# A hybrid RWKV-7 and mLSTM layer on eight cores: order of the sample group's head pairs, and two buffers for the mLSTM state

### What does this kernel compute?

```python
def rwkv7_mix(r, k, v, wl, al, S0, ...):
    def step(S, inp):
        rt, dt, kt, vt, kkt, at = inp
        sk = jnp.einsum('bhij,bhj->bhi', S, kkt)
        S = (S * dt[:, :, None, :]
             - sk[..., :, None] * (kkt * at)[..., None, :]
             + vt[..., :, None] * kt[..., None, :])
        return S, jnp.einsum('bhij,bhj->bhi', S, rt)

def mlstm_chunkwise(q, k, v, i_pre, logf, C0, n0, m0):
    def step(carry, inp):
        ...
        s = jnp.einsum('bhtd,bhsd->bhts', qc, kc) * w_ts
        num = (jnp.einsum('bhts,bhsd->bhtd', s, vc)
               + w_in[..., None] * jnp.einsum('bhij,bhtj->bhti', C, qc))
        den = jnp.sum(s, axis=-1) + w_in * jnp.einsum('bhj,bhtj->bht', n, qc)
        h = num / jnp.maximum(jnp.abs(den), jnp.exp(-m_t))[..., None]
        ...
        C_new = dec[..., None, None] * C + jnp.einsum('bhs,bhsi,bhsj->bhij', ws, vc, kc)
        n_new = dec[..., None] * n + jnp.einsum('bhs,bhsj->bhj', ws, kc)
        return (C_new, n_new, m_new), h
```

### What was edited?

C gets a second buffer (Hs_odd, in the memory of the weight ring), and its load for pair hp + 1 is asked for at the start of pair hp. n of all pairs comes in with one transfer ahead of the first C. The decay product nd moves from m7 to m2, where n0 is read. GpSimd no longer copies the transposed N (NMp): level 0 of r6 reads it from ATb. GpSimd's order in a pair was copy, casts, Hn, mw, D, mb, mkk, casts; it becomes D (right after KS), mb, mkk, casts, Hn, mw, casts. The load of the next S is asked for after r9's second half instead of r5. The order of a pair is written out in place of the even merge.

```diff
--- before.py
+++ after.py
@@ -350,7 +350,7 @@
 
     ring = Place(k.nc, k.wf_at)
     k.Hr = Box()
-    k.Hr.in_, k.Hr.H0, k.Hr.D, k.Hr.out = ring("HsR", (128, 16, 64)), ring("H0R", (128, 16, 64)), ring("DR", (128, 16, 64)), ring("HoR", (128, 16, 64))
+    k.Hr.in_, k.Hr.H0, k.Hr.D, k.Hr.out, Hs_odd = (ring(n, (128, 16, 64)) for n in ("HsR", "H0R", "DR", "HoR", "HsC"))
     assert ring.at <= k.wf_at + NF * 4096
     k.idh, k.rowmb = sb("idh", (128, 64)), sb("rowmb", (128, 16), BF16)
     s.PhiT, s.yT = sb("PhiT", (128, 16, 64)), sb("yT", (128, 128))
@@ -359,7 +359,8 @@
     s.hnd, s.st16 = sb("hnd", (128, 2, 65)), sb("st16", (128, 16))
     k.SETS = [s]
     k.twb, k.Vt, k.bon = sb("f_tw", (128, 128)), sb("Vt", (128, 512), MX), sb("bon", (128, 8))
-    k.Hs_in, k.H0s, k.Hn, k.Ho = sb("Hs_in", (128, 16, 64)), sb("H0s", (128, 16, 64)), sb("Hn", (128, 16, 64)), sb("Ho", (128, 16, 64))
+    Hs_even, k.H0s, k.Hn, k.Ho = sb("Hs_in", (128, 16, 64)), sb("H0s", (128, 16, 64)), sb("Hn", (128, 16, 64)), sb("Ho", (128, 16, 64))
+    k.Hs_in = [Hs_even, Hs_odd]
     k.GTx = k.Ho[:].rearrange("p s j -> p (s j)").rearrange("p (k t) -> p k t", t=128)
     k.st8, k.st8b = sb("st8", (128, 8, 4)), sb("st8b", (128, 8, 4))
     k.g8 = {n: sb("g_" + n, (8, 128)) for n in ("sp", "Bn", "a", "M", "t")}
@@ -370,7 +371,7 @@
     k.rtmp = k.PSs[:, 0:4, :]
     k.vext = sb("vext", (128, 8, 65), MX)
     k.Hb, k.oT = k.OB[:].rearrange("p (h i) -> p h i", i=64), sb("oT", (128, 8, 128), BF16)
-    k.SGa, k.MGb, k.mgT = k.Hs_in[:].rearrange("p s j -> p (s j)"), sb("MGb", (128, 1024), BF16), sb("mgT", (128, 8, 128), BF16)
+    k.SGa, k.MGb, k.mgT = Hs_even[:].rearrange("p s j -> p (s j)"), sb("MGb", (128, 1024), BF16), sb("mgT", (128, 8, 128), BF16)
     k.hTf2 = k.hTf[:].rearrange("p k t -> p (k t)")
     k.xo, k.yt = k.XY[:, 0:1024], k.XY[:, 1024:2048]
 
@@ -616,20 +617,21 @@
 def pe_S_r6(k, hp, lev):
     pe, m, RA, RV, s = k.pe, k.m, k.RA, k.RV, k.SETS[0]
     cur, xc = (s.NM[lev % 2], s.X[lev % 2])
+    curT = [cur[:, 1, e, :] if lev else s.ATb[:, e, 0:128] for e in range(2)]
     pe.wait_ge(*RV.emptied("X", 0, hp, lev))
     if lev:
         pe.wait_ge(*RA.emptied("NM", 0, hp, lev))
     else:
-        pe.wait_ge(*m.at("NMp", 0, hp))
+        pe.wait_ge(*RV.emptied("ATb", 0, hp))
     pa = RV.fill(pe, "X", 0, hp, lev + 1)[:, 0, :]
     for e in range(2):
-        i = mm(pe, pa[:, 128 * e:128 * e + 128], cur[:, 1, e, :], xc[:, 128 * e:128 * e + 128])
+        i = mm(pe, pa[:, 128 * e:128 * e + 128], curT[e], xc[:, 128 * e:128 * e + 128])
     i.then_inc(RV.full, 1)
     if lev < 2:
         pp4 = RA.fill(pe, "NM", 0, hp, lev + 1).rearrange("p (a e c) -> p a e c", a=2, e=2)
         for e in range(2):
-            mm(pe, pp4[:, 0, e, :], cur[:, 1, e, :], cur[:, 0, e, :])
-            i = mm(pe, pp4[:, 1, e, :], cur[:, 0, e, :], cur[:, 1, e, :])
+            mm(pe, pp4[:, 0, e, :], curT[e], cur[:, 0, e, :])
+            i = mm(pe, pp4[:, 1, e, :], cur[:, 0, e, :], curT[e])
         i.then_inc(RA.full, 1)
 
 
@@ -767,16 +769,16 @@
 
 def pe_S_m2(k, hp):
     pe, m, RV = k.pe, k.m, k.RV
-    pe.wait_ge(*m.at("n0", hp))
+    pe.wait_ge(*m.at("n0"))
     pb = RV.fill(pe, "n0", hp)[:, 0, :]
-    mm(pe, pb[:, 0:16], k.XY[0:16, 1024:1152], k.ident[0:16, 0:16]).then_inc(RV.full, 1)
+    mm(pe, pb[:, 0:16], k.XY[0:16, 1024 + 128 * hp:1152 + 128 * hp], k.ident[0:16, 0:16]).then_inc(RV.full, 1)
 
 
 def pe_S_m3(k, hp, s0):
     pe, RV = k.pe, k.RV
-    pe.wait_ge(*k.m.at("st_inC", hp))
+    pe.wait_ge(*k.m.at(f"st_inC{hp % 2}", hp))
     pp = RV.fill(pe, "Ct0", hp, s0)
-    pe_per_seq(k, [pp[:, e, :] for e in range(2)], s0, lambda q, sl: k.Hs_in[sl, q, :], lambda q, sl: k.ident[sl, sl], 64).then_inc(RV.full, 1)
+    pe_per_seq(k, [pp[:, e, :] for e in range(2)], s0, lambda q, sl: k.Hs_in[hp % 2][sl, q, :], lambda q, sl: k.ident[sl, sl], 64).then_inc(RV.full, 1)
 
 
 def pe_S_m4(k, hp):
@@ -822,7 +824,7 @@
     pe, m, RV = k.pe, k.m, k.RV
     pe.wait_ge(*m.at("nn", hp))
     pb = RV.fill(pe)[:, 0, :]
-    mm(pe, pb[0:16, 0:128], k.XY[:, 1200:1216], k.ident[:]).then_inc(RV.full, 1)
+    mm(pe, pb[0:16, 0:128], k.XY[:, 1700:1716], k.ident[:]).then_inc(RV.full, 1)
 
 
 def pe_tail(k):
@@ -1454,6 +1456,7 @@
     cp(v, k.qf[:], k.QK[:, hp, :]).then_inc(*V.put())
     v.wait_ge(*V.last)
     tt(v, k.qn[:].rearrange("p (s u) -> p s u", u=8), k.qf[:].rearrange("p (s u) -> p s u", u=8), k.n0T[:].unsqueeze(2).to_broadcast([128, 16, 8]), ALU.mult).then_inc(*V.put())
+    tt(v, k.nd[:], k.n0T[:], k.decsel[:, :, hp], ALU.mult).then_inc(*V.put("nd", hp))
 
 
 def dve_S_m3(k, hp, s0):
@@ -1504,10 +1507,9 @@
 
 def dve_S_m7(k, hp):
     v, m, V, RV = k.dve, k.m, k.V, k.RV
-    tt(v, k.nd[:], k.n0T[:], k.decsel[:, :, hp], ALU.mult).then_inc(*V.put())
     pb = RV.take(v)[:, 0, :]
-    v.wait_ge(*V.last)
-    tt(v, k.XY[:, 1200:1216], k.nd[:], pb[:, 0:16], ALU.add).then_inc(*V.frees(RV))
+    v.wait_ge(*m.at("nd", hp))
+    tt(v, k.XY[:, 1700:1716], k.nd[:], pb[:, 0:16], ALU.add).then_inc(*V.frees(RV))
     v.wait_ge(*V.last)
     v.memset(k.st8b[:, 0, 3:4], 0.0).then_inc(*V.put("nn", hp))
 
@@ -1572,21 +1574,18 @@
     pool_casts(k, 20)
 
 
-def pool_S_r4(k, hp):
-    g, m, G, RV, s = k.gps, k.m, k.G, k.RV, k.SETS[0]
-    g.wait_ge(*RV.emptied("ATb", 0, hp))
-    cp(g, s.NM[0][:, 1, :, :], s.ATb[:, :, 0:128]).then_inc(*G.put("NMp", 0, hp))
-    if hp < 3:
-        pool_casts(k, (23, 29, 34)[hp])
-
-
-def pool_S_r8k(k, hp):
-
-    g, m, G, RA, s = k.gps, k.m, k.G, k.RA, k.SETS[0]
+def pool_S_r3b(k, hp):
+
+    g, m, G, s = k.gps, k.m, k.G, k.SETS[0]
     g.wait_ge(*m.at("KS", 0, hp))
     if hp:
         g.wait_ge(*m.at("PhiT", hp - 1))
     tt(g, k.Hr.D[:], k.idh[:].unsqueeze(1).to_broadcast([128, 16, 64]), s.pLt[:, 0:16].unsqueeze(2).to_broadcast([128, 16, 64]), ALU.mult).then_inc(*G.put("D", hp))
+
+
+def pool_S_r8k(k, hp):
+
+    g, m, G, RA, s = k.gps, k.m, k.G, k.RA, k.SETS[0]
     g.wait_ge(*RA.emptied("KBt", 0, hp))
     if hp:
         g.wait_ge(*RA.filled("Sn", hp - 1, 8, 1))
@@ -1594,7 +1593,7 @@
     tt(g, s.mb[:], b_.unsqueeze(2).to_broadcast([128, 2, 16, 64]), k.cs["rowms"][:].unsqueeze(1).unsqueeze(3).to_broadcast([128, 2, 16, 64]), ALU.mult).then_inc(*G.put("mb", hp))
     tt(g, s.mkk[:], k_.unsqueeze(2).to_broadcast([128, 2, 16, 64]), k.cs["rowms"][:].unsqueeze(1).unsqueeze(3).to_broadcast([128, 2, 16, 64]), ALU.mult).then_inc(*G.put("mkk", hp))
     if hp < 3:
-        pool_casts(k, (26, 32, 36)[hp])
+        pool_casts(k, (23, 29, 34)[hp])
 
 
 def pool_S_tap(k, j):
@@ -1609,14 +1608,16 @@
 
     g, m, G, RV, s = k.gps, k.m, k.G, k.RV, k.SETS[0]
     if s0:
-        g.wait_ge(*m.at("st_inC", hp))
+        g.wait_ge(*m.at(f"st_inC{hp % 2}", hp))
         g.wait_ge(*m.at("gtok", 0))
         if hp:
             g.wait_ge(*m.at("st_newC", hp - 1))
-        tt(g, k.Hn[:], k.Hs_in[:], k.decsel[:, :, hp:hp + 1].to_broadcast([128, 16, 64]), ALU.mult).then_inc(*G.put("Cd", hp))
+        tt(g, k.Hn[:], k.Hs_in[hp % 2][:], k.decsel[:, :, hp:hp + 1].to_broadcast([128, 16, 64]), ALU.mult).then_inc(*G.put("Cd", hp))
         g.wait_ge(*m.at("kw", hp))
         w_ = s.kw[:].rearrange("p (e j) -> p e j", e=2)
         tt(g, k.mw[:], w_.unsqueeze(2).to_broadcast([128, 2, 16, 64]), k.cs["rowms"][:].unsqueeze(1).unsqueeze(3).to_broadcast([128, 2, 16, 64]), ALU.mult).then_inc(*G.put("mw", hp))
+        if hp < 3:
+            pool_casts(k, (26, 32, 36)[hp])
 
 
 
@@ -1658,16 +1659,14 @@
 def sp_S_state(k, what, hp):
 
     sp, m = k.nc.sync, k.m
-    if hp:
-        sp.wait_ge(*(k.RA.filled("H0", hp - 1, 8, 1) if what == "S" else k.RV.filled("Ct0", hp - 1, 8)))
-        if what == "C":
-            sp.wait_ge(*m.at("Cd", hp - 1))
-    dst, src = (k.Hr.in_, k.S0) if what == "S" else (k.Hs_in, k.C0)
+    if what == "S" and hp:
+        sp.wait_ge(*k.RA.filled("H0", hp - 1, 8, 1))
+    if what == "C" and hp > 1:
+        sp.wait_ge(*k.RV.filled("Ct0", hp - 2, 8))
+        sp.wait_ge(*m.at("Cd", hp - 2))
+    dst, src = (k.Hr.in_, k.S0) if what == "S" else (k.Hs_in[hp % 2], k.C0)
     for e in range(2):
-        sp.dma_start(out=dst[sl_(e), :, :], in_=src[:, 2 * hp + e, :, :].rearrange('s i j -> i s j')).then_inc(*m.dma('st_in' + what, hp))
-    if what == "C":
-        sp.wait_ge(*(k.RV.filled("n0", hp - 1) if hp else m.at("sso")))
-        sp.dma_start(out=k.XY[0:16, 1024:1152], in_=k.n0.rearrange('s h j -> s (h j)')[:, hp * 128:(hp + 1) * 128]).then_inc(*m.dma('n0', hp))
+        sp.dma_start(out=dst[sl_(e), :, :], in_=src[:, 2 * hp + e, :, :].rearrange('s i j -> i s j')).then_inc(*m.dma('st_inS' if what == 'S' else f'st_inC{hp % 2}', hp))
 
 
 def sp_S_stored(k, what, hp):
@@ -1710,6 +1709,8 @@
     sp.wait_ge(*m.at('mT8', 0))
     sp.dma_start(out=k.sm_o.rearrange('s h -> h s'), in_=k.mT8[:, 0:16], allow_slow_non_contiguous=True).then_inc(*m.dma('pout'))
     sp.wait_ge(*k.RV.filled("cvs", 2))
+    sp.wait_ge(*m.at("sso"))
```

(28 more changed lines are left out.)

### What did one profiled run look like?

One profiled execution on the slowest core, in us unless ns is written; L12 is line 12 of the kernel. 1 busy time (PEld: TensorE's weight loads), 2 busy tenths in 40 slices (PEclk: granted clock), 3 DMA queues, 4 the chain that ended last, 5 costly groups with the idle time before them and its releaser, 6 DMA issues.

```text
span 1345.8 us, 38951 instructions; the slowest of 8 cores (1328.9 to 1345.8 us)
## 1 busy us (share of the span) xinstructions
PE 1077.1 (80%) x16232; PEld 886.0 (66%) x16232; DVE 960.8 (71%) x1904; ACT 752.2 (56%) x1567; POOL 208.2 (15%) x323
## 2 busy tenths in 40 slices
PE   7794177655836278899999999999999998989976
PEld 7793165544623257678778777777778876867855
DVE  0010154567461288999999999999999998999974
ACT  1000012212321397887877877878868878767552
POOL 0001022254120001112102011110201200200200
PEclk9976596666667589899999999999999999988989
DMA  8989943897515446246577567568658646737655
GB/s 228 201 202 188 137 135 48 127 119 118 142 33 156 151 165 205 88 145 219 153 229 232 176 206 252 167 188 260 189 160 265 191 141 228 224 113 216 212 172 192
DMA packets 134795, 234.50 MB, mean 174 GB/s; under 512 B 43002, under 2 KB 44347, under 8 KB 134060
## 3 DMA queue, kind: packets, MB, share of 16 engines
q1 hardware_dynamic: 130720, 210.68, 50.5%
q0 software_dynamic: 1152, 18.12, 11.0%
q10 hardware_dynamic: 2748, 3.21, 1.0%
HBM read 236.37 MB, written 31.85 MB: 199 GB/s over the span
## 4 chain that ended last, share of the span: by engine, by line
PE 45%; DVE 25%; DMA 13%; ACT 9%; issue 5%; SPq 2%; POOL 1%; DVEq 0%; ACTq 0%
PE pv L168 28%; PE pa L168 16%; DMA sb_wr<-wblk 5%; DMA sb_stg<-wblk 3%; DVE sb_acc L139 2%; DVE sb_nd L133 2%; DMA sb_wf<-w_ada 2%; SPq L1667 2%; ACT L154 1%; DVE sb_gt L139 1%; ACT sb_junk L154 1%; DMA y<-sb_xp 1%; DVE sb_xp L139 1%; DVE sb_TT L133 1%; DVE sb_PTp L139 1%
## 5 line engine op out<-in xcount | busy, mean ns | idle before, releaser
L168 PE MATMUL pv<-sb_hTp,sb_wr 128*128 128x256 bf16 x1984 | 241.0, 277 | 6.4 <-DMA sb_wr<-wblk 3.0
L168 PEld LDWEIGHTS pv<-sb_hTp,sb_wr 128*128 128x128 bf16 x1984 | 192.0, 99 | 39.2 <-issue 5.4
L168 PE MATMUL pa<-sb_hTp,sb_wr 128*128 128x256 bf16 x1152 | 140.2, 277 | 9.6 <-DMA sb_wr<-wblk 7.2
L168 PEld LDWEIGHTS pa<-sb_hTp,sb_wr 128*128 128x128 bf16 x1152 | 110.1, 99 | 29.5 <-issue 5.3
L139 DVE SCALAR_TENSOR_TENSOR sb_acc<-sb_QKr,sb_pconv,sb_acc 128x256 f32<-128x256 f32 x192 | 101.2, 568 | 3.6 <-ACT sb_acc L154 0.2
L168 PE MATMUL pv<-sb_sT,sb_wf 128*128 128x17 f32 x384 | 79.2, 366 | 8.9 <-DMA sb_wf<-w_ada 8.4
L168 PEld LDWEIGHTS pv<-sb_sT,sb_wf 128*128 128x128 f32 x384 | 79.1, 321 | 9.1 <-DMA sb_wf<-w_ada 8.5
L154 ACT ACT_TABLE_LOAD x62 | 79.5, 1283 | 2.7 <-PEq L3164 1.1
L133 DVE TENSOR_TENSOR sb_TT<-sb_TT,pv 128x256 bf16<-128x256 bf16 x128 | 54.0, 422 | 14.3 <-PE pv L168 1.1
L154 ACT ACTIVATE sb_NN<-pa 128x512 bf16<-128x512 f32 (+1 forms) x110 | 58.3, 543 | 4.4 <-PE pa L168 4.4
L133 POOL TENSOR_TENSOR sb_Hm<-sb_Ht,sb_pLt 128x260 f32<-128x260 f32 x32 | 25.7, 802 | 223.9 <-DVE sb_Hp L133 223.9
(11 more groups left out here) (559 smaller groups left out, 2880.1 us busy)
## 6 DMA issues: line engine op xcount, KB each, us to landing
sb_wr<-wblk SPq DMA_DIRECT2D x272, 512.0 KB, 4.8
wblk<-wblk_in POOLq DMA_DIRECT2D x34, 512.0 KB, 13.4
sb_stg<-wblk SPq DMA_DIRECT2D x34, 512.0 KB, 8.3
sb_wf<-w_ada SPq DMA_DIRECT2D x24, 512.0 KB, 8.9
sb_xh<-xall SPq DMA_DIRECT2D x16, 512.0 KB, 5.7
sb_xp<-xall SPq DMA_DIRECT2D x16, 512.0 KB, 4.2
y<-sb_xp SPq DMA_DIRECT2D x16, 512.0 KB, 3.4
sb_HsR<-S SPq DMA_DIRECT2D x8, 256.0 KB, 17.3
```

Source lines behind the costliest of these rows:

```text
L168: return self.carry(self.h.matmul(out, **kw))
```

### How fast was the old version?

| | |
|---|---|
| time, median of 3 | 1345.25 us (1342.59 to 1346.63) |
| profiled execution, its own time | 1346.89 us |
| its span, slowest of 8 cores (core 5) | 1345.8 us |
| spans of all cores | 1328.9 to 1345.8 us |
| busy, PE / PEld / DVE / ACT / POOL | 80% / 66% / 71% / 56% / 15% |
| 213 to 391 us (the four head pairs) | PE 117.47, DVE 105.76, ACT 44.15, POOL 67.24 us busy; granted clock 0.62 |
| 391 to 450 us (the tail) | PE 23.07, DVE 23.28 us busy |
| 450 to 1345 us (the prompt) | PE 800.12, DVE 795.03 us busy; granted clock 0.96 |

### What happened to the run time?

The kernel now needs 1.1% less time.

| | before | after |
|---|---|---|
| median of 6 | 1347.41 us | 1332.76 us |
| ratio after / before | | 0.9892 (95%: 0.9871 to 0.9913) |
| span of the profiled execution, slowest core | 1345.8 us | 1330.2 us |
| median span of the 8 cores | 1337.8 us | 1319.6 us |
| until VectorE has decsel ("gates"), median | 211.1 us | 212.0 us |

The last four rows are the same four stretches of all eight cores, cut at three instructions: VectorE's first copy to decsel, its first reduction behind the pairs, and the first load of the prompt. The kernel is 1.1% faster, 14.6 us, and the median core shows where: 19.2 us in the pairs, 2.4 in the tail, nothing in the prompt. The ratio is one of fast executions; one of the six before, at 1378.11 us, was a slow one.

What follows compares the result with a forecast made beforehand. Neither engine full: chains of short TensorE and VectorE steps bound the head pairs, with VectorE waiting for GpSimd's masks. Gain 29 + 2.5 + 1.6 - 3 - 4 is 26, less about 2, 24 us; predicted 1321 us, range 1309 to 1335.

Steps and rivals of the forecast that it cites:

- That nd is a wait and not work, and ends with GpSimd's run: Head pairs, VectorE: nd's 6.44, 10.78 and 10.15 us in three pairs are waiting for GpSimd's unbroken run of masks.
- 6, 9, 9 and 5 us from the four pairs, 29 in all: Pairs 0 to 3: the new-state product starts 6, about 9, about 9 and 5 us earlier, 29 us together.
- 2.51 us for n goes, 2 to 3 us come for C in pair 0: Transfers: the 2.51 us wait for n goes; the first C load, asked for before r4, costs 2 to 3 us.
- The copy of N, 0.4 us a pair: GpSimd in the head pairs: its copy of N, now gone, gives 0.4 us a pair, 1.6 in the sum.
- The 2-column operations still meet mw, 4 us in all: VectorE, mLSTM output: its small operations still meet mw, about 1 us a pair, mostly beside the path; 4 subtracted.
- The transfers crowd each other, 2 us: Head pairs: the loads of S and C crowd each other; about 2 us subtracted for the denser transfers.
- All of it reaches the end: Tail and prompt start only after the samples, so nearly all of the gain should reach the kernel's end.
- The strongest case against: Pairs: stall only moves to the output's operations, TensorE waits at each pair's head for S and C; about 1352 us; slower 0.03.

### Why the kernel got faster, and why by less than predicted

**The main cause.** VectorE stood still. Small VectorE operations whose inputs both lie in SBUF waited while GpSimd worked through its masks (mw, D, mb, mkk, 12.6 us without a gap): on the slowest core the 128x16 product nd took 6.4, 10.8 and 10.2 us in the first three pairs, and two operations on a 2-column tile 5.5 us in the fourth; all eight cores show the same, 33.4 us in the median. After the change nd runs before GpSimd begins (0.18 us) and the masks are done before the 2-column operations come; the four head pairs of the median core fell from 175.2 to 156.0 us. With nd moved alone they took 163.0 us and the kernel was 0.9893 of before, with GpSimd's order changed alone 162.3 us and 0.9911. It got faster by less than the forecast 24 us because the written order took back 12.7 us of the 31.9 us that the rest of the change gave in the pairs, and 14.6 of the 19.2 us that were left reached the slowest core.

The Trainium skill (SBUF — State Buffer, "Who interferes with whom") says that a VectorE instruction with two SBUF inputs contends with a GpSimd instruction that reads SBUF, through a read port they share, while one with at most one SBUF input outside the 2-port modes does not. The traces agree: during mw, in the second pair of the slowest core before, the addition with one input in PSUM kept its 0.42 us, and the product of two SBUF tiles behind it took 10.85 us.

```profile
275.72 0.42 DVE L133 TENSOR_TENSOR sb_Xa<-sb_Xb,pv 128x256 bf16<-128x256 bf16 x1 [0.56 <-PE pv L168]
```

The Trainium skill (SBUF — State Buffer, "Summary: rules for kernel authors") says that in such a case the second one to issue fully blocks until the first finishes. The wait measured here was longer: nd began within mw, 1.8 us before its end, and was passed by three further GpSimd instructions (D, mb, mkk) before it ran.

**Point by point.**

- *That nd is a wait and not work, and ends with GpSimd's run:* right on every core in the first three pairs, where nd ended 0.04 to 0.05 us after mkk. In the fourth it ended with mw, after 0.45 to 1.38 us.
- *6, 9, 9 and 5 us from the four pairs, 29 in all:* this is the step that was too large for the change as it was made. The forecast was that the new-state product would start that much earlier in its pair; it started 3.5, 7.7, 6.9 and 3.8 us earlier, and the pairs got shorter by 3.4, 7.7, 7.1 and 1.5 us. With everything of the change but its written order (the old even merge put back for all engines but GpSimd) the product started 9.2, 9.3, 8.6 and 4.5 us earlier, the pairs gave 9.2, 9.1, 8.6 and 4.6, and the kernel took 0.9776 of before. That is near the estimate, though not a measure of the stalls alone: these figures also hold the wait for n and the copy of N, and up to 3.1 us of stall a pair was left. All parts together gave 31.9 us there, where 24 were forecast. So the gain of the parts was, if anything, priced too low, and the order was left out.
- *The missing term, the written order:* it costs 156.0 - 143.3 = 12.7 us in the pairs. I had treated the new order as neutral beside its earlier C load. It puts m4 (the queries times C, 64 matmuls) and two copies of its result between the second and the third addition to X, and the evictions of r9's second half on ScalarE right in front of the eviction that the second level needs. In pairs 1 and 2 the first addition ended at about the same time behind ATb as with the even merge (4.6 to 4.9 against 4.7 to 5.1 us), the second after 6.6 to 6.8 against 5.7 to 6.0, and the third after 10.4 against 7.2 to 7.4. So in these pairs 2.2 to 2.3 of the 3.1 us lie where m4 stands. It also ran slower in its new place: on one core it took 3.59 us at a granted clock of 0.50, the lower level of 1.2 GHz, where with the even merge, soon behind the transposes of S and C, it took 2.04 us in a stretch at 0.91; the medians of the four pairs are 2.7 to 3.0 us against 2.0. In pair 0 the order puts m1's f32 matmuls ahead of r2's, and from VectorE's copy to decsel to KS it took 9.7 us against 7.0. That it keeps the 2-column operations behind PhiT gave back 3.4 us a pair (last X to PhiT 2.8 against 6.2), and most of that was lost again between PhiT and the next pair (13.1 against 10.1).
- *2.51 us for n goes, 2 to 3 us come for C in pair 0:* the first is right, and was more on other cores: TensorE's wait for n there was 2.5 to 8.5 us before and at most 0.9 after. The second was too large for most: its wait for C is 2.8 us on one core, 0.5 to 1.2 on four and none on three.
- *The copy of N, 0.4 us a pair:* I priced its busy time. What it costs when mb stands behind it is the wait for ATb: mb started 5.2 us behind KS with the copy in front and 2.6 us with it gone and the old merge kept. No run took the copy alone, nor the later request for the next S.
- *The 2-column operations still meet mw, 4 us in all:* not in the written order, where they took 0.16 us each; with the even merge they did, for about 2 to 3 us in each of the last three pairs on most cores.
- *The transfers crowd each other, 2 us:* of about the right size with the second buffer (three cores wait 2.4 to 5.6 us for S in one pair), and far too small without it. I had not seen that the two parts that carry the gain need the other two: with nd and the masks moved but C in one buffer and n coming pair by pair, TensorE waited up to 12.0 us for n and the pairs took 169.0 us, 6 more than with nd moved alone. Loading n once brought that to 156.2 us, the second buffer for C instead to 155.5.
- *All of it reaches the end:* right for the median core, whose span fell by 18.2 us. The time is that of the slowest core and fell by 14.6; in the profiled execution the slowest core had decsel, where the pairs begin, only at 227.0 us, 15 later than the median one and ahead of the pairs that the change reorders. Over all six executions after, the slowest core stands 10.6 us above the median one (median), and over twelve of the kernel before 8.9 us, so slowest and median core lie apart in both kernels; what makes a core late stays open.

The strongest case against, that the stall would only move and the kernel end slower, was half right: with nd moved alone the stall did move, to the 2-column operation, and lasted 7.0 us in the second pair instead of 10.8. It was also cheaper because less stood behind it: TensorE had other products to compute meanwhile, and from ATb to the last X it took 7.2 us instead of 17.0. The other half, TensorE waiting at the head of each pair for S and C, shows in the kernel after only as the waits for C in pair 0 and as 2.4 to 5.6 us for S in one pair on three cores.

### What carries over to other kernels?

When an operation on a few columns takes microseconds, look at what GpSimd does in the same stretch and at where the operation's inputs lie; then either put it ahead of GpSimd's run, or see to it that what comes behind it in VectorE's order is needed late. A part that shortens a stage also moves up the demand for its transfers: try it together with the prefetch, since here the same two parts gave 6 us with one C buffer and per-pair loads, and 32 with two C buffers and n loaded once, the copy gone and the old merge kept. When steps of a second chain are merged by hand into a serial one, price every step that lands between two links, also the evictions that it puts in front of theirs.

### What did the runs show of the hardware that I had not expected?

- A waiting VectorE operation doesn't get in at each border between GpSimd instructions. nd, begun 1.8 us before mw's end, was passed by D, mb and mkk; in the fourth pair a first 2-column operation got in at the border of mb and mkk after 1.99 us, and the next one then waited 3.54 us for all of mkk.
- SyncE was held 25.47 us in asking for an 8 KB transfer behind 512 KB of C that moved in rows of 256 bytes while GpSimd's weight casts were in flight. C's halves landed after 28.7 and 29.5 us there, and after 16.8 and 19.0 on a core that ran ahead. With nd moved, GpSimd's new order and two buffers for C, the request in the second pair went out before that pair's casts and after the last ones had landed, and its halves landed after 3.6 to 6.2 us on all cores.
